# State space layer on one core: quarter turns by crossed half copies on ScalarE instead of TensorE products, and two banks for the input products

## The chip, the core and the metric

The kernel runs on one core of a Trainium2 chip. The metric is the device time of one execution in microseconds (us), the median over several runs. The engines are TensorE (PE, with its weight loads PEld), VectorE (DVE), ScalarE (ACT), GpSimd (POOL) and SyncE (SP), which issues most transfers. TensorE writes to eight PSUM banks of 128 x 512 numbers.

## The reference

The network is four layers on 512 tokens of width 1024: an S5 state space layer with a gated output, stick-breaking attention, a Mamba-2 layer and differential attention, with gated feed-forward blocks after the first two. The change touches only the S5 layer. Cut to what matters:

```python
def s5_mixer(xn, w_in, ..., w_glu):
    u = xn @ w_in
    a_bar = exp(lam * dt)                       # complex, 64 groups x 64 states
    b_bar = ((a_bar - 1) / lam) * b_mat         # complex
    # state: h[t] = a_bar * h[t-1] + b_bar u[t];  output y[t] = Re(c_mat h[t])
    y = y + d_skip * u
    val, gate = split(gelu(y) @ w_glu)
    return val * sigmoid(gate)
```

## The kernel before

The 64 groups are worked in eight rounds q = 0 to 7 of eight groups. The 512 tokens are 64 blocks of eight. Inside a block the output comes from a small table `Mt`. From block to block goes a complex state, with the real parts of 64 states in partitions 0 to 63 (`LOW`) and the imaginary parts in 64 to 127 (`UP`). The complex factor is split into a real decay (`rho`) and a rotation. A round turns its input by cosine and sine (`rot`), runs a real scan over 64 blocks, and turns the result back. Such a turn is x*cos + x'*sin, where x' is x with the halves crossed and one of them negated: the quarter turn.

The steps of one round, and who does them:

- `inB` and `inC` (`combine`, L2087, DVE): the tables `Bp` and `CA`, in three operations each, two rounds ahead.
- `turnB` (`turn_b_pe`, L2105): eight transposes of `Bp`; ACT copies them to `BT`.
- `near` (`near_pe`, L2124; `near_act`, L2135): products for `Mt`, copied by ACT to `ksb` and sent through DRAM.
- `drive` (`drive_pe`, L2170): eight products of `BT` with the input blocks `U` into bank 6. ACT (`drive_act`, L2205) makes sine and cosine in three activations, copies the bank to `V`, and then makes the angles of the next round in eight short ones (`angles_act`, L2184).
- `swap` (`swap_pe`, L2240): one product of `V` with the 128 x 128 matrix `mturn` into bank 7, the quarter turn of the input.
- `scan` (`scan_dve`, L2246): bank 7 times sine, `V` times cosine, their sum, and the scan into `Ss`. The scan of round q+1 overwrites `Ss`, so it waits until `read` of round q is done (the wait on `Yp`).
- `state` (`state_pe`, L2264; `state_dve`, L2270): the quarter turn of `Ss` as a product with `turn` into bank 0, then bank 0 times sine into `H` and `Ss` times cosine in place. From round 5 on (`APART`) DVE adds both.
- `read` (`read_pe`, L2288): the output, 24 products of 64 or 63 columns up to round 4 and 16 from round 5. ACT copies the bank to `Y` (`read_act`, L2304), SP stores it.

A float32 product is worked in two passes, so the trace shows twice as many matmuls. The order of the steps is one written list, `s5_order()`, which each engine walks in its own stream; semaphores hold the streams together, and an engine never passes an instruction that waits. Around the rounds stand the last input products (`dense`, `half`), the activations and gelu of `post`, and the first products of the gate (`glu`, `early`, `third`).

Of the kernel before, what the change touches and what calls it, by code (L numbers as in the profile page):

```python
# [8 lines left out]
P = 128  # L9
# [7 lines left out]
NC = 64  # L17
# [24 lines left out]
for _name, _w in PARAMS:  # L42
# [3 lines left out]

CONSTS = [("ones", 128), ("sel", 32), ("spread", 128), ("ident", 128), ("ntri", 128), ("nones", 128),
          ("upper", 128), ("slower", 128), ("nupper", 128), ("low", 128), ("alibi", 512)]
S5_CONSTS = [("turn", 128), ("mturn", 128), ("count", 64)]
CCOL = {}  # L50
_n = 0
for _name, _w in CONSTS:
# [25 lines left out]


def s5_constants():  # L80
    turn = np.zeros((P, P))
    turn[np.arange(64) + 64, np.arange(64)] = -1.0
    turn[np.arange(64), np.arange(64) + 64] = 1.0
    count = np.broadcast_to(np.arange(64.0)[None, :], (P, 64))
    return np.concatenate([turn, -turn, count], axis=1).astype(np.float32)

# [9 lines left out]
def s5_order():  # L98


    posts = {3: "0a 1a", 4: "2a 3a"}
    out = [("dense", 0), ("use", 0), ("dense", 1), ("use", 1), ("load", 0), ("prep", 4),
           ("dense", 2), ("use", 2),
           ("load", 1), ("prep", 5), ("dense", 3), ("use", 3), ("prep", 6), ("dense", 4), ("inB", 0), ("turnB", 0),
           ("use", 4), ("dense", 5), ("prep", 7), ("drive", 0), ("inC", 0), ("near", 0), ("loadbc", 3), ("inB", 1),
           ("use", 5), ("turnB", 1), ("swap", 0), ("inC", 1), ("dense", 6), ("near", 1)]
    for q in range(8):
        if q < 4:
            out.append(("loadbc", q + 4))
        if q < 6:  # L110
            out.append(("load", q + 2))
        if q < 7:
            out.append(("drive", q + 1))
        if q == 6:
            out.append(("splithigh", 0))
        out.append(("scan", q))
        if q < 6:
            out.append(("inB", q + 2))
        if q == 0:
            out.append(("use", 6))  # L120
        if q == 6:
            out += [("postc", 0), ("postc", 1), ("posta", 4), ("posta", 5)]
        if q == 7:
            out += [("postb", 2), ("postb", 3)]
        if q == 5:
            out.append(("early", 0))
        out.append(("state", q))
        if q == 0:
            out.append(("dense", 7))
        if q in (2, 3):  # L130
            out.append(("half", q - 2))
        if q == 5:
            out.append(("early", 1))
        if q < 6:
            out.append(("turnB", q + 2))
        if q < 7:
            out.append(("swap", q + 1))
        if q == 4:
            out += [("postb", 0), ("postb", 1)]
        if q < 6:  # L140
            out.append(("inC", q + 2))
        if q == 3:
            out.append(("use", 7))
        if q == 7:
            out.append(("glu", 0))
        out.append(("read", q))
        if q < 6:
            out.append(("near", q + 2))
        for s in posts.get(q, "").split():
            out.append(("post" + s[1], int(s[0])))  # L150
    return out + [("splitlow", 0), ("postc", 2), ("postc", 3), ("glu", 1), ("third", 0), ("third", 1), ("postb", 4),
                  ("postb", 5), ("postc", 4), ("postc", 5), ("posta", 6), ("posta", 7), ("glu", 2), ("glu", 3),
                  ("third", 2), ("third", 3), ("postb", 6), ("postc", 6), ("glu", 4), ("glu", 5), ("third", 4),
                  ("third", 5), ("postb", 7), ("postc", 7), ("glu", 6), ("third", 6), ("glu", 7)]
# [1808 lines left out]
W = NQ  # L1963
# [204 lines left out]


def drive_pe(K, pe, q):  # L2170
    take(pe, 6, ("V", q + 1))
    pe.wait_ge("BT", 2 * q + 2)
    pe.wait_ge(f"ul{q % 3}", 128 * (q // 3 + 1))
    for i in range(8):
        mm = pe.e.matmul(K.bank[6][:, i * NC:(i + 1) * NC], K.BT[q % 2][:, i, :], K.U[q % 3][:, i, :], start=(i == 0),
                         stop=True, skip_group_check=True)
    mm.then_inc(K.S["Vp"], 1)

# [26 lines left out]
def drive_act(K, act, q):  # L2205
    c, s = K.rot[q % 2][:, 0], K.rot[q % 2][:, 1]
    act.wait_ge("trig", q + 1)
    act.other("sin")
    act.e.activation(s, K.rsc[:, :, :], ACT.Sin, scale=-6.283185).then_inc(K.S["rot"], 1)
    act.e.activation(c, K.rsc[:, :, :], ACT.Abs, scale=6.283185).then_inc(K.S["rot"], 1)  # L2210
    act.wait_ge("rot", 4 * q + 2)
    act.wait_ge("prep", 2)
    act.e.activation(c, c, ACT.Sin, scale=-1.0, bias=K.quarter[:, :]).then_inc(K.S["rot"], 1)
    act.wait_ge("Vp", q + 1)
    act.wait_ge("vr", q - 1)
    act.e.activation(flat(K.V[q % 2]), K.bank[6][:, :], ACT.Copy).then_inc(K.S["V"], 1)


def rho_act(K, act, q):
# [17 lines left out]
                               op1=ALU.subtract).then_inc(K.S["trig"], 1)  # L2237


def swap_pe(K, pe, q):  # L2240
    take(pe, 7, ("vr0", q + 1))
    pe.wait_ge("V", q + 1)
    pe.e.matmul(K.bank[7][:, :], K.five("mturn"), flat(K.V[q % 2]), start=True, stop=True).then_inc(K.S["turned"], 1)


def scan_dve(K, dve, q):  # L2246
    c, s, V, e = K.rot[q % 2][:, 0], K.rot[q % 2][:, 1], K.V[q % 2], dve.e
    dve.wait_ge("turned", 2 * q + 1)
    dve.wait_ge("rot", 4 * q + 1)
    dve.wait_ge("S", q)  # L2250
    e.tensor_tensor(K.vr[:, :, :], K.bank[7][:, :].rearrange("p (g c) -> p g c", g=W), s, ALU.mult).then_inc(
        K.S["vr0"], 1)
    dve.wait_ge("rot", 4 * q + 3)
    own(K, dve, "dve", e.tensor_tensor(V[:, :, :], V[:, :, :], c, ALU.mult))
    dve.wait_ge("vr0", q + 1)
    e.tensor_tensor(K.vr[:, :, :], K.vr[:, :, :], V[:, :, :], ALU.add).then_inc(K.S["vr"], 1)
    dve.wait_ge("rot", 4 * q + 4)
    dve.wait_ge("vr", q + 1)
    dve.wait_ge("H", q)
    dve.wait_ge("Yp", min(q, APART))  # L2260
    e.tensor_tensor_scan(flat(K.Ss), flat(K.rho), flat(K.vr), 0.0, ALU.mult, ALU.add).then_inc(K.S["S"], 1)


def state_pe(K, pe, q):  # L2264
    take(pe, 0, ("H0", q + 1))
    pe.wait_ge("S", q + 1)
    pe.e.matmul(K.bank[0][:, :], K.five("turn"), flat(K.Ss), start=True, stop=True).then_inc(K.S["turned"], 1)


def state_dve(K, dve, q):  # L2270


    c, s, S, H, e, n = K.rot[q % 2][:, 0], K.rot[q % 2][:, 1], K.Ss, K.H, dve.e, NC - 1
    b = K.bank[0][:, :].rearrange("p (g c) -> p g c", g=W)
    dve.wait_ge("Yp", q)
    if q == APART:
        e.memset(H[:, :, 0:1], 0.0).then_inc(K.S["dve"], dve.up())
    dve.wait_ge("turned", 2 * q + 2)
    e.tensor_tensor(H[:, :, 1:NC], b[:, :, 0:n], s[:, :, 0:n], ALU.mult).then_inc(K.S["H0"], 1)
    if q < APART:  # L2280
        e.tensor_tensor(S[:, :, 0:n], S[:, :, 0:n], c[:, :, 0:n], ALU.mult).then_inc(K.S["H"], 1)
        return
    own(K, dve, "dve", e.tensor_tensor(S[:, :, 0:n], S[:, :, 0:n], c[:, :, 0:n], ALU.mult))
    dve.wait_ge("H0", q + 1)
    e.tensor_tensor(H[:, :, 1:NC], H[:, :, 1:NC], S[:, :, 0:n], ALU.add).then_inc(K.S["H"], 1)
# [110 lines left out]
def s5_pe(K, pe):  # L2396
# [6 lines left out]
    for what, q in S5_ORDER:  # L2403
        if what == "dense" and 1 < q < 7:
            product(K, pe, "a_w_in", q, FIRST[q], x, ("us", q + 1))
        elif what == "half":
            product_half(K, pe, "a_w_in", 7, FIRST[7], x, ("us", 8), q)
        elif what == "drive":
            drive_pe(K, pe, q)
        elif what == "swap":  # L2410
            swap_pe(K, pe, q)
        elif what == "state":
            state_pe(K, pe, q)
        elif what == "read":
            read_pe(K, pe, q)
        elif what == "turnB":
            turn_b_pe(K, pe, q)
        elif what == "near":
            near_pe(K, pe, q)
        elif what in ("glu", "early"):  # L2420
            next(glu)
        elif what == "third":
            next(third)
# [14 lines left out]
def s5_act(K, act):  # L2438
# [13 lines left out]
    for what, q in S5_ORDER:  # L2452
# [6 lines left out]
        elif what == "drive":  # L2459
# [2 lines left out]
                rho_act(K, act, 0)  # L2462
            if q < 7:
                angles_act(K, act, q + 1)
        elif what == "state" and q < 7:
            rho_act(K, act, q + 1)
        elif what == "read":
            read_act(K, act, q)
        elif what == "turnB":
            if q == 0:  # L2470
                split_hi(K, act, done("a_w_in", 5) + LA)
            turn_b_act(K, act, q)
            if q >= 2:
                round_act(K, act, q)
        elif what == "near":
            near_act(K, act, q)
        elif what == "postb":
            post_act(K, act, q)
            if q == 1:
                act.other("sin")  # L2480
# [704 lines left out]
```

## Time and profile before

| | us |
|---|---|
| median of 3 runs | 2043.66 |
| lowest and highest run | 2043.35, 2044.16 |
| the profiled execution's own time | 2039.99 |
| its span in the trace | 2038.2 |

```profile
span 2038.2 us, 24989 instructions
PE 1974.3 (97%) x9428; PEld 1562.9 (77%) x9428; DVE 1379.2 (68%) x2045; ACT 865.4 (42%) x1342; POOL 253.2 (12%) x231
PE   7899999999999999999999999899999999999997
PEclk9899999999999999999999999999999999999999
PE 78%; DVE 13%; ACT 4%; issue 3%; DMA 1%; SPq 0%; DVEq 0%; ACTq 0%
```

The second line has the busy time of each engine and its share of the span. The next two cut the span into 40 slices of 51 us: tenths of busy TensorE, and tenths of the full clock that TensorE was granted. The last line is the chain that ended last, by engine. The S5 rounds lie between about 60 and 176 us, in the second to fourth slice.

### The profile page before, as it was taken

How to read it: one execution, taken by the hardware profiler on the slowest of the kernel's cores; microseconds unless marked ns; L12 is line 12 of the kernel's file. 1: busy time of each engine (PE TensorE's matmuls, PEld its weight loads, DVE VectorE, ACT ScalarE, POOL GpSimd, SP SyncE). 2: the span in 40 equal slices, each digit the busy share in tenths (PEclk: the TensorE clock that was granted, in tenths of full speed). 3: DMA queues.
4: the chain of work that ended last, by engine and by line, in shares of the span. 5: the costliest groups of instructions: out<-in, count | busy, mean ns of one | idle time of the engine just before them, and what ended most of it. 6: DMA issues, size and time to landing. Idle time of an engine off the chain costs nothing.

```text
span 2038.2 us, 24989 instructions
## 1 busy us (share of the span) xinstructions
PE 1974.3 (97%) x9428; PEld 1562.9 (77%) x9428; DVE 1379.2 (68%) x2045; ACT 865.4 (42%) x1342; POOL 253.2 (12%) x231
## 2 busy tenths in 40 slices
PE   7899999999999999999999999899999999999997
PEld 5787888888888776788888887677777777876665
DVE  7996477536645449757635654878888888437986
ACT  5565243222234348643222323444443444236773
POOL 3040100000010000010000001224333332000002
PEclk9899999999999999999999999999999999999999
DMA  7455322232233220032233223211222223322012
GB/s 225 108 135 151 104 83 101 84 115 94 85 102 104 93 83 11 2 109 86 85 107 107 93 78 93 83 63 51 79 79 77 78 63 98 98 79 74 29 32 78
DMA packets 79623, 178.33 MB, mean 87 GB/s; under 512 B 17680, under 2 KB 31248, under 8 KB 79504
## 3 DMA queue, kind: packets, MB, share of 16 engines
q1 hardware_dynamic: 75792, 169.92, 26.7%
q0 software_dynamic: 3424, 6.23, 1.3%
q8 instruction: 75, 1.23, 0.2%
q10 hardware_dynamic: 288, 0.59, 0.1%
q14 instruction: 44, 0.36, 0.1%
HBM read 169.43 MB, written 7.27 MB: 87 GB/s over the span
## 4 chain that ended last, share of the span: by engine, by line
PE 78%; DVE 13%; ACT 4%; issue 3%; DMA 1%; SPq 0%; DVEq 0%; ACTq 0%
PE psum L430 19%; PE psum L433 19%; PE psum L431 19%; DVE wl L401 2%; PE psum L855 1%; PE psum L856 1%; PE psum L857 1%; PE psum L471 1%; PE psum L474 1%; PE psum L472 1%; PE psum L452 1%; PE psum L455 1%; PE psum L453 1%; PE psum L1700 1%; PE psum L2613 1%
## 5 line engine op out<-in xcount | busy, mean ns | idle before, releaser
L401 DVE TENSOR_TENSOR wl<-raw,wh 128x1024 fp32r<-128x1024 f32 (+3 forms) x337 | 390.6, 1161 | 329.9 <-ACT wh L390 329.4
L430 PE MATMUL psum<-xh,wh 128*128 128x512 f32 x1368 | 542.4, 396 | 0.1
L433 PE MATMUL psum<-xh,wl 128*128 128x512 f32 x1368 | 533.4, 390 | 1.3 <-DVE wl L401 1.3
L431 PE MATMUL psum<-xl,wh 128*128 128x512 f32 x1368 | 532.8, 389 | 0.0
L390 ACT ACTIVATE wh<-raw 128x1024 fp32r<-128x1024 f32 (+3 forms) x337 | 315.5, 938 | 282.8 <-PE psum L433 178.8
L430 PEld LDWEIGHTS psum<-xh,wh 128*128 128x128 f32 x1368 | 257.3, 188 | 61.7 <-issue 5.5
L433 PEld LDWEIGHTS psum<-xh,wl 128*128 128x128 f32 x1368 | 257.0, 188 | 56.8 <-DVE wl L401 2.9
L431 PEld LDWEIGHTS psum<-xl,wh 128*128 128x128 f32 x1368 | 257.2, 188 | 55.3 <-issue 2.8
L578 POOL TENSOR_TENSOR rs<-rs,sq 128x512 f32<-128x512 f32 x41 | 54.2, 1323 | 1086.6 <-ACT sq L563 1086.5
L430 PE MATMUL psum<-fh,wh 128*128 128x512 f32 x352 | 136.9, 389 | 0.0
L431 PE MATMUL psum<-fl,wh 128*128 128x512 f32 x352 | 136.9, 389 | 0.0
L433 PE MATMUL psum<-fh,wl 128*128 128x512 f32 x352 | 136.9, 389 | 0.0
L675 DVE TENSOR_TENSOR h<-h,psum 128x512 f32<-128x512 f32 x88 | 60.2, 684 | 70.4 <-PE psum L433 68.0
L471 PE MATMUL psum<-xh,wh 128*128 128x512 f32 x160 | 66.6, 416 | 13.3 <-ACT wh L390 11.0
L431 PEld LDWEIGHTS psum<-fl,wh 128*128 128x128 f32 x352 | 66.1, 188 | 13.8
L430 PEld LDWEIGHTS psum<-fh,wh 128*128 128x128 f32 x352 | 66.1, 188 | 13.7
L433 PEld LDWEIGHTS psum<-fh,wl 128*128 128x128 f32 x352 | 66.1, 188 | 13.6
L541 ACT ACTIVATE xh<-h,par 128x512 fp32r<-128x512 f32 x64 | 44.1, 716 | 64.1 <-DVE h L675 55.3
L1661 ACT ACTIVATE mE<-psum 128x384 f32<-128x384 f32 x32 | 15.7, 490 | 112.8 <-DVE mE L1652 112.8
L474 PE MATMUL psum<-xh,wl 128*128 128x512 f32 x160 | 62.8, 392 | 0.0
L472 PE MATMUL psum<-xl,wh 128*128 128x512 f32 x160 | 62.6, 391 | 0.0
L727 ACT ACTIVATE ny<-ny 128x512 f32<-128x512 f32 x22 | 13.9, 632 | 110.3 <-DVE ny L764 110.3
(499 smaller groups left out, 3365.7 us busy)
## 6 DMA issues: line engine op xcount, KB each, us to landing
raw<-d_w SPq DMA_DIRECT2D x224, 512.0 KB, 3.5
raw<-d_w SPq DMA_DIRECT2D x32, 384.0 KB, 3.1
raw<-d_w SPq DMA_DIRECT2D x48, 256.0 KB, 2.6
raw<-d_w SPq DMA_DIRECT2D x32, 320.0 KB, 2.9
Mt<-d_kd SPq DMA_DIRECT2D x64, 64.0 KB, 2.4
bc<-d_bc SPq DMA_DIRECT2D x8, 256.0 KB, 3.4
d_ud<-ust SPq DMA_DIRECT2D x8, 256.0 KB, 3.3
U<-d_ud POOLq DMA_DIRECT2D x64, 32.0 KB, 3.0
```

Of the source, the lines that this page charges most:

```text
L390: act.e.activation(K.wh[n % NH][:, 0:COLS[n]], K.raw[n % RAW][:, 0:COLS[n]], ACT.Copy).then_inc(K.S["hi"], 1)
L401: dve.e.tensor_tensor(K.wl[n % NH][:, 0:COLS[n]], K.raw[n % RAW][:, 0:COLS[n]], K.wh[n % NH][:, 0:COLS[n]].bitcast(F32), ALU.subtract).the ...
L430: pe.e.matmul(b[:, :], WH[:, o:o + P], XH, start=(k == k0), stop=False)
L431: pe.e.matmul(b[:, :], WH[:, o:o + P], XL, start=False, stop=False)
L433: mm = pe.e.matmul(b[:, :], WL[:, o:o + P], XH, start=False, stop=(k == k1 - 1))
L452: pe.e.matmul(b[:, :], WH[:, o:o + P], XH, start=(k == 0), stop=False)
L471: pe.e.matmul(b[:, :], WH[:, o:o + P], XH, start=(k == 0), stop=False)
L472: pe.e.matmul(b[:, :], WH[:, o:o + P], XL, start=False, stop=False)
L474: mm = pe.e.matmul(b[:, :], WL[:, o:o + P], XH, start=False, stop=(k == 7))
L541: act.e.activation(K.xh[:, k, :], K.h[:, k, :], ACT.Copy, scale=K.par(gain, k)).then_inc(K.S["xh"], 1)
L578: pool.e.tensor_tensor(K.acc[:, :], K.acc[:, :], K.sq[k % 2][:, :], ALU.add).then_inc(K.S["acc"], 1)
L675: dve.e.tensor_tensor(K.h[:, m, :], K.h[:, m, :], K.bank[bank][:, :], ALU.add).then_inc(K.S[signal], 1)
```

## The change

The constants `turn` and `mturn`, the functions `swap_pe` and `state_pe`, and the step `swap` are gone. ACT makes both quarter turns: it copies each half of the partitions to the other half, one of the two with scale -1. The input product goes to bank 6 in even rounds and bank 7 in odd ones. DVE now reads the input product itself from its bank (times cosine) and the turned copy in `V` (times sine). The turned state is put into the same buffer `V`, which is free by then.

```diff
 def drive_pe(K, pe, q):
-    take(pe, 6, ("V", q + 1))
+    bank = 6 + q % 2
+    take(pe, bank, ("vr0", 2 * q + 1))
...
 def drive_act(K, act, q):
...
     act.wait_ge("Vp", q + 1)
-    act.wait_ge("vr", q - 1)
-    act.e.activation(flat(K.V[q % 2]), K.bank[6][:, :], ACT.Copy).then_inc(K.S["V"], 1)
+    act.wait_ge("H0", q - 1)
+    V, b = flat(K.V[q % 2]), K.bank[6 + q % 2]
+    act.e.activation(V[LOW, :], b[UP, :], ACT.Copy).then_inc(K.S["V"], 1)
+    act.e.activation(V[UP, :], b[LOW, :], ACT.Copy, scale=-1.0).then_inc(K.S["V"], 1)
+
+def state_act(K, act, q):
+    act.wait_ge("S", q + 1)
+    S, turned = flat(K.Ss), flat(K.V[q % 2])
+    act.e.activation(turned[LOW, :], S[UP, :], ACT.Copy, scale=-1.0).then_inc(K.S["turned"], 1)
+    act.e.activation(turned[UP, :], S[LOW, :], ACT.Copy).then_inc(K.S["turned"], 1)
...
-def swap_pe(K, pe, q):
-    take(pe, 7, ("vr0", q + 1))
-    pe.wait_ge("V", q + 1)
-    pe.e.matmul(K.bank[7][:, :], K.five("mturn"), flat(K.V[q % 2]), start=True, stop=True).then_inc(K.S["turned"], 1)
...
 def scan_dve(K, dve, q):
-    dve.wait_ge("turned", 2 * q + 1)
+    dve.wait_ge("Vp", q + 1)
+    dve.wait_ge("rot", 4 * q + 3)
+    dve.wait_ge("S", q)
+    e.tensor_tensor(K.vr[:, :, :], K.bank[6 + q % 2][:, :].rearrange("p (g c) -> p g c", g=W), c,
+                    ALU.mult).then_inc(K.S["vr0"], 1)
+    dve.wait_ge("V", 2 * q + 2)
     dve.wait_ge("rot", 4 * q + 1)
-    dve.wait_ge("S", q)
-    e.tensor_tensor(K.vr[:, :, :], K.bank[7][:, :].rearrange("p (g c) -> p g c", g=W), s, ALU.mult).then_inc(
-        K.S["vr0"], 1)
-    dve.wait_ge("rot", 4 * q + 3)
-    own(K, dve, "dve", e.tensor_tensor(V[:, :, :], V[:, :, :], c, ALU.mult))
-    dve.wait_ge("vr0", q + 1)
+    e.tensor_tensor(V[:, :, :], V[:, :, :], s, ALU.mult).then_inc(K.S["vr0"], 1)
+    dve.wait_ge("vr0", 2 * q + 2)
...
-def state_pe(K, pe, q):
-    take(pe, 0, ("H0", q + 1))
-    pe.wait_ge("S", q + 1)
-    pe.e.matmul(K.bank[0][:, :], K.five("turn"), flat(K.Ss), start=True, stop=True).then_inc(K.S["turned"], 1)
...
     dve.wait_ge("turned", 2 * q + 2)
-    e.tensor_tensor(H[:, :, 1:NC], b[:, :, 0:n], s[:, :, 0:n], ALU.mult).then_inc(K.S["H0"], 1)
+    e.tensor_tensor(H[:, :, 1:NC], K.V[q % 2][:, :, 0:n], s[:, :, 0:n], ALU.mult).then_inc(K.S["H0"], 1)
...
-        elif what == "state" and q < 7:
-            rho_act(K, act, q + 1)
+        elif what == "state":
+            state_act(K, act, q)
+            if q < 7:
+                rho_act(K, act, q + 1)
```

ACT's stream in round 2 of the kernel before, from the copies to `ksb` of round 3 on (`rot` is sine and cosine, `sq` the angles of the round after next):

```order
L2141 ACTIVATE ksb<-psum 16x512 x2
L2209 ACTIVATE rot<-sq 128x512
L2210 ACTIVATE rot<-sq 128x512
L2213 ACTIVATE rot<-rot,quarter 128x512
L2216 ACTIVATE V<-psum 128x512
L2192 ACTIVATE sq<-five,tau 128x64 x8
L2223 ACTIVATE rho<-s5small 128x8x63
```

The same place in the changed kernel (`xs` is the state `Ss`):

```order
L2135 ACTIVATE ksb<-psum 16x512 x2
L2204 ACTIVATE rot<-sq 128x512
L2205 ACTIVATE rot<-sq 128x512
L2208 ACTIVATE rot<-rot,quarter 128x512
L2212 ACTIVATE V<-psum 64x512
L2213 ACTIVATE V<-psum 64x512
L2187 ACTIVATE sq<-five,tau 128x64 x8
L2220 ACTIVATE V<-xs 64x512
L2221 ACTIVATE V<-xs 64x512
L2228 ACTIVATE rho<-s5small 128x8x63
```

One copy has become two, and the two copies of the state stand behind the eight angle activations.

TensorE's stream in round 1 of the kernel before, from the last product of `read` of round 0 (L2298) through `near`, `drive`, `state`, `turnB` and `swap` to the first of `read` of round 1:

```order
L2298 MATMUL psum<-xs,CA 128x63
L2130 MATMUL psum<-CA,Bp 16x128 x8
L2175 MATMUL psum<-U,BT 128x64 x8
L2267 MATMUL psum<-xs,five 128x512
L2112 MATMUL psum<-con,Bp 128x128 x8
L2243 MATMUL psum<-V,five 128x512
L2295 MATMUL psum<-U,Mt 128x64
```

The same place in the changed kernel:

```order
L2291 MATMUL psum<-xs,CA 128x63
L2124 MATMUL psum<-CA,Bp 16x128 x8
L2170 MATMUL psum<-U,BT 128x64 x8
L2106 MATMUL psum<-con,Bp 128x128 x8
L2288 MATMUL psum<-U,Mt 128x64
```

The two products of 512 columns, `state` and `swap`, are gone; nothing else moved. DVE's stream has the same operations in the same order.

## Rows read from the trace of the kernel before

**Rows 1.** TensorE in time, round 2: start us, us, engine, line, operation, form, count.

```profile
105.30 1.50 PE L2130 MATMUL psum<-CA,Bp 128*16 128x128 f32 x16
106.73 2.00 PE L2175 MATMUL psum<-U,BT 128*128 128x64 f32 x16
108.56 1.08 PE L2267 MATMUL psum<-xs,five 128*128 128x512 f32 x2
...
113.11 1.02 PE L2243 MATMUL psum<-V,five 128*128 128x512 f32 x2
113.97 0.33 PE L2295 MATMUL psum<-U,Mt 128*128 128x64 f32 x2
...
119.37 1.50 PE L2130 MATMUL psum<-CA,Bp 128*16 128x128 f32 x16
```

**Rows 2.** VectorE in time, round 2: scan, H, next scan.

```profile
105.50 1.23 DVE L2261 TENSOR_TENSOR_SCAN xs<-rho,sq 128x512 f32<-128x512 f32 x1 [1.55 <-PE psum L2298]
...
110.16 0.68 DVE L2279 TENSOR_TENSOR H<-psum,rot 128x504 f32<-128x504 f32 x1
...
119.94 1.22 DVE L2261 TENSOR_TENSOR_SCAN xs<-rho,sq 128x512 f32<-128x512 f32 x1 [2.06 <-PE psum L2298]
```

**Rows 3.** ScalarE in time, round 2.

```profile
106.90 1.20 ACT L2141 ACTIVATE ksb<-psum 16x512 f32<-16x512 f32 x2 [0.89 <-PE psum L2130]
108.00 0.61 ACT L2209 ACTIVATE rot<-sq 128x512 f32<-128x512 f32 x1
...
109.91 0.60 ACT L2216 ACTIVATE V<-psum 128x512 f32<-128x512 f32 x1
110.41 2.01 ACT L2192 ACTIVATE sq<-five,tau 128x64 f32<-128x64 f32 x8
```

**Rows 4.** ScalarE in time, rounds 0, 5, 6 and 7.

```profile
82.09 0.61 ACT L2223 ACTIVATE rho<-s5small 128x504 f32<-128x504 f32 x1
...
148.42 1.28 ACT L2209 ACT_TABLE_LOAD   x1
...
163.17 1.05 ACT L390 ACTIVATE wh<-raw 128x1024 fp32r<-128x1024 f32 x1
164.11 0.61 ACT L2223 ACTIVATE rho<-s5small 128x504 f32<-128x504 f32 x1
...
169.17 0.60 ACT L2308 ACTIVATE Y<-psum 128x512 f32<-128x512 f32 x1 [4.45 <-PE psum L2300]
...
172.92 0.63 ACT L2352 ACTIVATE xh<-py 128x512 fp32r<-128x512 f32 x1
```

**Rows 5.** TensorE in time, rounds 0 and 1.

```profile
78.34 1.08 PE L2267 MATMUL psum<-xs,five 128*128 128x512 f32 x2
79.62 1.09 PE L2112 MATMUL psum<-con,Bp 128*128 128x128 f32 x8 [0.20 <-DVE Bp L2102]
...
81.44 0.41 PE L2295 MATMUL psum<-U,Mt 128*128 128x64 f32 x2
...
88.89 1.87 PE L2130 MATMUL psum<-CA,Bp 128*16 128x128 f32 x16 [1.91 <-DVE CA L2102]
90.69 3.68 PE L2175 MATMUL psum<-U,BT 128*128 128x64 f32 x16
```

**Rows 6.** Stretches: us, busy by engine (count), granted clock, DMA share, GB/s.

```profile
66.00:69.00 3.00, 2.88 (x11) 2.36 (x11) 3.00 (x4) 1.72 (x4) 0.00 (x0) 0.50 0.16 27
69.50:88.00 18.50, 17.28 (x117) 14.09 (x115) 15.92 (x18) 9.23 (x21) 0.46 (x1) 1.00 0.60 162
90.00:100.00 10.00, 9.95 (x34) 6.87 (x33) 9.80 (x11) 7.72 (x18) 1.71 (x4) 0.50 0.47 95
101.00:175.00 74.00, 68.74 (x518) 58.02 (x516) 68.23 (x81) 47.45 (x97) 23.26 (x44) 1.00 0.57 136
```

**Rows 7.** TensorE in time, after read of rounds 4 and 7.

```profile
145.61 1.50 PE L2130 MATMUL psum<-CA,Bp 128*16 128x128 f32 x16
...
175.97 0.48 PE L2383 MATMUL psum<-xl,wh 128*128 128x512 f32 x1
```

More of the change, by code:

```diff
@@ L48 @@
           ("upper", 128), ("slower", 128), ("nupper", 128), ("low", 128), ("alibi", 512)]
-S5_CONSTS = [("turn", 128), ("mturn", 128), ("count", 64)]
+S5_CONSTS = [("count", 64)]
 CCOL = {}
@@ L80, in s5_constants @@
 def s5_constants():
[L81 to L85, printed above, removed]
+    return np.broadcast_to(np.arange(64.0)[None, :], (P, 64)).astype(np.float32)
 def pieces(k0, k1):
@@ L105, in s5_order @@
            ("use", 4), ("dense", 5), ("prep", 7), ("drive", 0), ("inC", 0), ("near", 0), ("loadbc", 3), ("inB", 1),
-           ("use", 5), ("turnB", 1), ("swap", 0), ("inC", 1), ("dense", 6), ("near", 1)]
+           ("use", 5), ("turnB", 1), ("inC", 1), ("dense", 6), ("near", 1)]
     for q in range(8):
@@ L135, in s5_order @@
             out.append(("turnB", q + 2))
-        if q < 7:
-            out.append(("swap", q + 1))
         if q == 4:
@@ L2174, in drive_pe @@
     for i in range(8):
-        mm = pe.e.matmul(K.bank[6][:, i * NC:(i + 1) * NC], K.BT[q % 2][:, i, :], K.U[q % 3][:, i, :], start=(i == 0),
+        mm = pe.e.matmul(K.bank[bank][:, i * NC:(i + 1) * NC], K.BT[q % 2][:, i, :], K.U[q % 3][:, i, :], start=(i == 0),
                          stop=True, skip_group_check=True)
@@ L2261, in scan_dve @@
     e.tensor_tensor_scan(flat(K.Ss), flat(K.rho), flat(K.vr), 0.0, ALU.mult, ALU.add).then_inc(K.S["S"], 1)
-def state_pe(K, pe, q):
-    take(pe, 0, ("H0", q + 1))
-    pe.wait_ge("S", q + 1)
-    pe.e.matmul(K.bank[0][:, :], K.five("turn"), flat(K.Ss), start=True, stop=True).then_inc(K.S["turned"], 1)
 def state_dve(K, dve, q):
     c, s, S, H, e, n = K.rot[q % 2][:, 0], K.rot[q % 2][:, 1], K.Ss, K.H, dve.e, NC - 1
-    b = K.bank[0][:, :].rearrange("p (g c) -> p g c", g=W)
     dve.wait_ge("Yp", q)
@@ L2409, in s5_pe @@
             drive_pe(K, pe, q)
[L2410 to L2413, printed above, removed]
         elif what == "read":
```

## The prediction

> **What bounds the kernel now.** Over the whole span TensorE is 97% busy, but what the change is worth is decided in the S5 rounds, so I read the timelines of three engines there, then the granted clock. TensorE first [rows 1]. In round 2 nothing on it waits: `near` starts at 105.30, right behind `read` of round 1, and the next `near` at 119.37, a period of 14.07 us: 1.43 for `near`, 1.83 for `drive`, the state product, twelve matmuls of the last input product, the transposes to 113.11, the swap product, and 5.40 for `read` (113.97 to 119.37). VectorE [rows 2] has slack: its next scan stands 2.06 us for `read`. ScalarE [rows 3] is idle for several us of a round, and looks free by its busy time. But it is a queue in order, and where it has work is what counts: `ksb` can start only behind `near`, at 106.90, sine and cosine follow at 108.00, the copy of `V` at 109.91, and eight angle activations from 110.41 to 112.3. VectorE took the turned state for `H` at 110.16, that is, before ScalarE had even begun the angles. In the later rounds VectorE and TensorE alternate as the bound: from `near` at 119.37 to the one at 145.61 there are two rounds in 26.24 us, and to the end of the last `read` at 175.97 another three in 30.36 us [rows 1, 7].
>
> **What goes.** Eight state and eight swap products. In round 2 they hold TensorE 0.9 us each [rows 1]: from 108.56 to about 109.5, and from 113.11 to 113.97. All of it is on the path in rounds 2 and 3, so their removal alone would give 2 x 1.8 = 3.6 us there, and some 4 us more in the stretch from 90 to 100 us, where they run at half clock [rows 6]. In later rounds they are shadowed by VectorE. DVE keeps its operations, and the second bank takes away a wait that cost nothing; both at 0 (between -0.3 and +0.3 in all: `H` now reads a copy and not a bank).
>
> **What is added.** ScalarE has three more activations a round: `V` twice instead of once, and two copies of the state. What does a copy of 64 partitions x 512 take? No row has one. From below: 16 partitions x 512 take 0.55 each (1.10 from 106.90 to 108.00 for two), so fewer partitions save nothing. From above: the three activations of sine and cosine, one of them with a bias operand, take 1.91 together (108.00 to 109.91), 0.64 each. The copy of `V` has a pitch of 0.50 (109.91 to 110.41) [rows 3]. I take 0.52, and 1.05 for a pair. The Trainium skill ("ScalarE: Activation LUTs", What ACT_TABLE_LOAD costs) gives an activation with immediate scale 186 ns + 0.833 ns an element along the free dimension, less 93 ns of overlap; that would be 0.52 for 512, and speaks likewise against half the partitions being half the time.
>
> **Where it stands.** The copies of the state are queued behind the angles. Counted from the end of `read` of the round before: `near` and its hand-over 1.6, `ksb` 1.1, sine and cosine 1.9, two copies of `V` 1.0, angles 1.9, two copies of the state 1.05, hand-over 0.1: the turned state is there after 8.7 us. Behind it on VectorE wait `H` and the cosine product (0.6 each and 0.1, so 1.3), and behind these `read`, which TensorE cannot pass. The round thus becomes 8.7 + 1.3 + 5.4 = 15.4 us. Before, `H` stood 4.9 us behind the end of `read`. Each round's `read` lets `near` start, `near` lets `ksb` start: it is a loop, and its length is paid in every round. TensorE's own work in round 2 is now 12.3 us, and so it is idle for 3 us ahead of `read`, in rounds without input product for over 5.
>
> **At full clock.** Round 0: the angles end at 82.1 [rows 4]. The first swap product, at half clock, is gone ahead of the rest (-0.8), the second copy of `V` adds 0.5, the state's copies 1.05, `H` and cosine 1.3 with hand-over: `read` starts at 84.3, not 81.44 [rows 5]. It ends at 89.7, which coincides with the tables `CA` (88.89 before, now 0.8 later). Rounds 1 to 4 at 15.4 end at 105.1, 120.5, 135.9, 151.3, against 105.30, 119.37, ... 145.61. Round 5 has a table load of 1.28 ahead of its sine [rows 4] and from here `H` takes three operations (2.1) and `read` 16 products instead of 24 (3.6): 8.7 + 1.3 + 2.15 + 3.6 = 15.75. Round 6 has no angles but a weight copy, 0.95 to the next start [rows 4]: 13.5. Round 7: between the copy `Y` at 169.17 and the two state copies stand a table load and four activations of gelu up to 173.5 [rows 4], 4.45 with the hand-over, so 4.45 + 1.05 + 2.25 + 3.6 = 11.35. The last `read` ends at 191.9 instead of 175.97 [rows 7]: **+16 us**. What follows (store of `Y`, gelu, gate) starts from there in both kernels, so the shift stays to the end.
>
> **The clock.** It makes this worse. At 88.89 TensorE had stood 1.91 us for `CA` [rows 5], and from 90 to 100 the granted clock was 0.50, 1.2 GHz, although TensorE was busy for 9.95 of these 10 us [rows 6]; `near`, `drive` and the state product did not bring it back, and it rose only after transposes and the swap product. After the first idle stretch (66 to 69) it rose as soon as the 512-column swap product ran. From 101 to 175 TensorE was idle for 5.3 us in all, and the clock was 1.00. In the changed kernel the idle stretches are 1.9 and 3.8 us before `read` of round 0 (79.6 and 84.3 are their ends) and 3 to 5 us in later rounds, and the products that stood at the return of the clock are just those removed. What is left between two idle stretches is `read`, `near` and `drive`, the kinds that left it low. `drive` took 3.47 at half clock (90.69 to 94.16) and 1.83 at full [rows 1, 5], a factor 1.9. At that factor `near` is 2.7, `read` 10.2 and the short `read` 6.8. A round at half clock: `drive` ends 6.2 after the last `read` and now holds up the copies of `V` (5.8 otherwise), so `V` 7.3, angles 9.2, state copies 10.3, `H` and cosine 11.7, `read` 21.9.
>
> **The sum.** Round 0 ends at 84.3 + 10.2 = 94.5; round 1 +21.9 = 116.4. Round 2 has the input product (5.2 at half clock), which I take to restore the clock for its `read`: 2.7 + 3.5 + 5.2 + 1.1 + 5.4 = 17.9, 134.3. Round 3 goes at full clock up to 3 us of idle and reads mostly at half: 10.0 + 9.6 = 19.6, 153.9. Round 4 21.9, 175.8 (145.61 before: +30). Round 5: 10.35 + 1.3 + 2.15 + 6.8 = 20.6, 196.4. Round 6: 18.4, 214.8. Round 7: 4.45 + 1.05 + 2.25 + 6.8 = 14.6, 229.4 (175.97 before): **+53 us**. The profiled execution took 2039.99 in all, 3.7 below the median of the runs. 2040.0 + 53 + 3.7 gives **2096**. Its own bounds: with one more `read` at half clock, 0.6 for each copy and a slow start of the gate products 2110; with rounds 2 and 3 wholly at full clock and one further return 2083.
>
> **Rivals.**
> 1. *The queue alone*: the clock stays up. +16, 2060. For it: 101 to 175 at 1.00 though TensorE waited 5.3 us in it. Against: 1.91 us was enough once, and here it is 3 and more in each round. 12%.
> 2. *Each `read` brings the clock back within itself*: a low spell as short as the first, which covers 66 to 69 and is over at 69.5 [rows 6], costs half of its 3.5 us, 1.75, in eight rounds: 16 + 14 = +30, 2074. Against it stand the 10 us with three kinds of busy matmuls. 20%. The Trainium skill ("TensorE: Matmul & The Clock Gate", What's actually happening) says that the throttled state is the default and that activity releases it. By that rule a `read` of many back-to-back products should release it, and the time would be this rival's; the trace agrees at 66 to 69.5, not at 90 to 100.
> 3. *Not slower*: if the state copies ran while VectorE is at the tables `Bp` (3.5 us between scan and `H`), they would be hidden, and the freed TensorE time would be won: 3.6 in rounds 2 and 3 and 2 to 4 at 90 to 100, about -6, 2038. The place is ScalarE's queue between scan and `H`, and the deciding point is whether the angles are done when the scan ends, at 106.7; they end at 112.3 [rows 2, 3], 5.6 us late. With the copies partly hidden in some rounds it would come out even. 6%.
> My forecast has 58%, and 4% is for more than 2110.
>
> **Range and chances.** What a measurement can tell from no change is 0.2%, 4 us. Range 2057 to 2110: it holds rivals 1 and 2 and the forecast. Faster 0.03, within 0.2% 0.04, slower 0.93.
>
> **What would show it.** Right: in VectorE's waits a new row, `H` for ScalarE's copy of `xs`, some 3 us a round; state copies right behind the eight angles; TensorE idle ahead of each `read` for `H`; the last `read` ends near 229; granted clock 0.50 in most of 83 to 125 and 145 to 229; behind it the same distances as before. Wrong: a clock of 1.00 there (2060), `H` not waiting (not slower), half copies of 0.3 (6 us less), or a `drive` row of 1.9 where the clock is low.

## The result and the profile after

The changed kernel takes 2103.53 us (median of 4 runs, 2100.57 to 2104.97), the kernel before on the same chip 2043.91 (4 runs, 2043.35 to 2048.07). The ratio is 1.0273, 95% interval 1.0241 to 1.0305: it is slower by 2.7%. Forecast were 2096, with a range of 2057 to 2110. The profiled execution took 2104.97 in all, 65.0 more than that of the kernel before.

The page of the changed kernel:

```profile
span 2103.2 us, 24934 instructions
PE 2007.9 (95%) x9396; PEld 1601.9 (76%) x9396; DVE 1379.8 (66%) x2045; ACT 882.1 (42%) x1366; POOL 253.2 (12%) x231
PE   7887799999999999999999999999999999999997
PEclk9665699999999999999999999999999999999999
```

TensorE has 32 matmuls fewer and is nevertheless busy for 33.6 us more (2007.9 against 1974.3). So each takes longer, and the digits of the clock say where: 6, 6, 5, 6 in the second to fifth slice, which held a 9 or an 8 before. Behind them these digits are the same.

The waits between 80 and 240 us: engine, line, what it waited for; us in total, times, longest.

```profile
DVE H L2272 <- ACT V L2221: 48.9, 8, 8.6
...
PE psum L2288 <- DVE H L2278: 19.8, 3, 7.6
...
PE psum L2288 <- DVE xs L2274: 14.1, 4, 4.5
```

The first row has no counterpart before. VectorE waits eight times, once a round, for the second copy of the state (L2221), and TensorE behind it for VectorE (19.8 in rounds 5 to 7, 14.1 in rounds 1 to 4).

ScalarE in time, round 1, the answer to [rows 3]: start us, us, engine, line, operation, form, count, idle before.

```profile
100.94 0.59 ACT L2212 ACTIVATE V<-psum 64x512 f32<-64x512 f32 x1 [0.55 <-PE psum L2170]
101.56 0.59 ACT L2213 ACTIVATE V<-psum 64x512 f32<-64x512 f32 x1
102.17 2.02 ACT L2187 ACTIVATE sq<-five,tau 128x64 f32<-128x64 f32 x8
104.21 0.63 ACT L2220 ACTIVATE V<-xs 64x512 f32<-64x512 f32 x1
104.86 0.63 ACT L2221 ACTIVATE V<-xs 64x512 f32<-64x512 f32 x1
105.52 0.62 ACT L2228 ACTIVATE rho<-s5small 128x504 f32<-128x504 f32 x1
```

The queue is as forecast: the state copies stand right behind the eight angle activations, and `V` waits 0.55 for a `drive` at half clock. Not as forecast is the distance from one half copy to the next: 0.62 (100.94 to 101.56) and 0.61 for the input, 0.65 and 0.66 for the state, so 1.23 and 1.31 for a pair instead of 1.05.

VectorE in the same round, the answer to [rows 2], and in the last round:

```profile
105.53 0.68 DVE L2272 TENSOR_TENSOR H<-V,rot 128x504 f32<-128x504 f32 x1 [5.71 <-ACT V L2221]
...
228.64 0.68 DVE L2272 TENSOR_TENSOR H<-V,rot 128x504 f32<-128x504 f32 x1 [8.60 <-ACT V L2221]
```

TensorE in time, the answer to [rows 1, 5, 7]: the starts of `near` (L2124), of `read` (L2288) and of `drive` (L2170) in the rounds of interest.

```profile
84.17 0.66 PE L2288 MATMUL psum<-U,Mt 128*128 128x64 f32 x2 [3.04 <-DVE H L2272]
94.57 2.72 PE L2124 MATMUL psum<-CA,Bp 128*16 128x128 f32 x16
...
107.06 0.66 PE L2288 MATMUL psum<-U,Mt 128*128 128x64 f32 x2 [4.45 <-DVE xs L2274]
117.46 2.62 PE L2124 MATMUL psum<-CA,Bp 128*16 128x128 f32 x16
120.01 2.00 PE L2170 MATMUL psum<-U,BT 128*128 128x64 f32 x16
...
129.33 0.41 PE L2288 MATMUL psum<-U,Mt 128*128 128x64 f32 x2 [3.62 <-DVE xs L2274]
139.03 2.72 PE L2124 MATMUL psum<-CA,Bp 128*16 128x128 f32 x16
...
237.72 0.77 PE L2376 MATMUL psum<-xl,wh 128*128 128x512 f32 x1
```

And stretches, the answer to [rows 6]: us, busy by engine (PE, PEld, DVE, ACT, POOL), granted clock, DMA share, GB/s.

```profile
82.00:118.00 36.00, 29.38 (x139) 27.71 (x140) 21.69 (x24) 14.51 (x30) 4.16 (x8) 0.50 0.33 77
118.00:122.00 4.00, 4.00 (x32) 3.25 (x31) 3.85 (x4) 1.96 (x5) 3.91 (x8) 0.77 0.44 94
122.00:130.00 8.00, 4.38 (x27) 3.62 (x26) 2.81 (x4) 7.81 (x18) 0.26 (x1) 1.00 0.52 107
130.00:146.00 16.00, 16.00 (x78) 14.81 (x78) 10.25 (x11) 4.13 (x7) 5.28 (x10) 0.50 0.26 61
...
194.00:242.00 48.00, 33.29 (x142) 30.31 (x143) 24.39 (x33) 18.58 (x30) 3.25 (x6) 0.50 0.31 73
```

From 82 to 118 us TensorE ran at 1.2 GHz throughout. Look at the fourth row beside the third: TensorE stood 3.62 us ahead of the `read` at 129.33, and the clock is still 1.00 up to 130. Here it falls when `read` has just begun, and stays at 0.50 while TensorE is busy for 16.00 of 16.00 us.

The last `read` ends at 237.72, before at 175.97: 61.75 of the 65.0 us lie in the eight rounds. Of the other 3.3, 1.9 come just behind them, where the first products of the gate still run at half clock to about 242; the rest appears near 1700 us, far from anything the change touches.

### The profile page after: what moved, and what is told of

It is laid out like the page before. It is cut to its first block, busy times and chain, and to the rows that moved or that the text cites. A ratio compares the mean times of both kernels' runs of the same rounds, so it can differ in the third digit from the quotient of the medians.

```text
span 2103.2 us, 24934 instructions
## 1 busy us (share of the span) xinstructions
PE 2007.9 (95%) x9396; PEld 1601.9 (76%) x9396; DVE 1379.8 (66%) x2045; ACT 882.1 (42%) x1366; POOL 253.2 (12%) x231
## 3 DMA queue, kind: packets, MB, share of 16 engines
q8 instruction: 75, 1.23, 0.2%
## 4 chain that ended last, share of the span: by engine, by line
PE 79%; DVE 11%; ACT 6%; issue 3%; DMA 0%; POOL 0%; POOLq 0%; DVEq 0%; SPq 0%; ACTq 0%
PE psum L424 18%; PE psum L427 18%; PE psum L425 18%; DVE wl L395 2%; PE psum L465 1%; PE psum L468 1%; PE psum L466 1%; PE psum L849 1%; PE psum L851 1%; PE psum L850 1%; PE psum L2288 1%; PE psum L446 1%; PE psum L2124 1%; PE psum L449 1%; PE psum L447 1%
## 5 line engine op out<-in xcount | busy, mean ns | idle before, releaser
L425 PE MATMUL psum<-xl,wh 128*128 128x512 f32 x1368 | 533.0, 390 | 0.0
L2288 PE MATMUL psum<-U,Mt 128*128 128x64 f32 x128 | 39.5, 411 | 37.0 <-DVE H L2278 19.8
L2288 PEld LDWEIGHTS psum<-U,Mt 128*128 128x128 f32 x128 | 33.3, 319 | 39.6 <-issue 36.2
```

The costliest lines, as they stand in the source:

```text
L425: pe.e.matmul(b[:, :], WH[:, o:o + P], XL, start=False, stop=False)
L2288: pe.e.matmul(o, K.Mt[q % 2][:, i, :], K.U[q % 3][:, i, :], start=(i == 0), stop=False, skip_group_check=True)
```

## The experiments

The ratios are to the kernel before, run on the same chip. They are what is to be compared, since the median of the kernel before was 2045.7 in the first group (17 runs), 2044.83 in the second (17) and 2044.83 in the third (29). Single executions of one kernel spread by more than some of these differences: those of the kernel before in the third group lie between 2040.95 and 2057.76. The theory: the place of the state copies in ScalarE's queue lengthens each round, and the idle stretches this makes on TensorE lower its clock. The rivals: the queue alone, the clock by the products that are gone, or the input turn.

### The input turn alone

```diff
 # kernel before, and of the change only this; the state product stays
+    act.e.activation(V[LOW, :], b[UP, :], ACT.Copy).then_inc(K.S["V"], 1)
+    act.e.activation(V[UP, :], b[LOW, :], ACT.Copy, scale=-1.0).then_inc(K.S["V"], 1)
```

> The kernel before with one half of the change: the input's quarter turn is made by ScalarE's crossed half copies and two banks, the swap products are gone; the state's turn stays a product on TensorE. In round 7 VectorE also waits for the copies before it reads the bank. My theory (what costs is the state's copies queued behind the angles, and the low clock that follows from the idle time): H does not wait for ScalarE, and rounds 2 and 3, bound by TensorE, become about 0.9 us shorter each; but the swap products are also missing at 96 to 100 us, so the low clock may last into read of round 1, worth up to 6 us. About 2048, between 2040 and 2056. Rival (the crossed half copies themselves, or the loss of any 512-column product, make the loss): over 2070.

Measured: 2050.14 us (10 runs), ratio 1.0015 (0.9994 to 1.0035). VectorE never waits for ScalarE ahead of `H`. Of the whole loss of 2.7% the input turn has 0.15%, which its interval does not tell from nothing.

### The state turn alone

```diff
 # kernel before, and of the change only this; the swap product stays
+    act.e.activation(turned[LOW, :], S[UP, :], ACT.Copy, scale=-1.0).then_inc(K.S["pe"], 1)
+    act.e.activation(turned[UP, :], S[LOW, :], ACT.Copy).then_inc(K.S["pe"], 1)
```

> The kernel before with the other half of the change: the state's quarter turn is made by ScalarE behind the eight angle activations, as in the changed kernel; the input's turn stays a product with its one copy. Theory: H waits for ScalarE in every round, TensorE idles ahead of read. The queue alone would be +13 (2057); the swap products may bring the clock back in some rounds, so between 2057 and 2090, about 2072; most of the loss is here. Rival (the two halves of the change share the loss evenly): about 2070 here and in the input part alike.

Measured: 2097.55 us (4 runs), ratio 1.0250 (1.0228 to 1.0272). In its waits the row of the changed kernel stands again:

```profile
DVE H L2287 <- ACT V L2225: 42.4, 8, 8.6
```

The loss is in this half of the change. Its size was missed (2057 to 2090 expected): I had given the swap products, which stay here, part of the clock. The clock is 0.70 from 100 to 140 us and 0.70 from 140 to 180 with them, so that they do not keep it up.

### The state copies ahead of the sines

```diff
         elif what == "drive":
+            if q:
+                state_act(K, act, q - 1)
             drive_act(K, act, q)
...
         elif what == "state":
-            state_act(K, act, q)
```

> The changed kernel with the two state copies moved ahead of the next round's sine and cosine in ScalarE's queue (in round 7 ahead of the gelu). Same work on every engine. Theory (place in the queue): the copies are done about 4.1 us after the end of read, before VectorE comes to H at 4.9 us, so the wait of H for ScalarE falls from 49 us in all to under 10; the rounds are 12.5 to 14 us again and the clock is low only at 83 to 120 us. 2038 to 2055, about 2045. Rival (ScalarE's amount of work, or crossed copies being slow, binds): stays above 2085.

Measured: 2062.32 us (8 runs), ratio 1.0070 (1.0047 to 1.0092). The same copies in another place of the same queue give back 2.0% of the 2.7%, some 41 us; the only other difference is one more wait of VectorE in round 7, for the copies of `V`. The waits of `H` for ScalarE fall from 48.9 to 3.8 us in all, as expected, but the time missed its range of 2038 to 2055. ScalarE and then VectorE in the same round:

```profile
95.39 0.63 ACT L2220 ACTIVATE V<-xs 64x512 f32<-64x512 f32 x1
96.04 0.63 ACT L2221 ACTIVATE V<-xs 64x512 f32<-64x512 f32 x1
96.69 0.63 ACT L2204 ACTIVATE rot<-sq 128x512 f32<-128x512 f32 x1
```

```profile
95.54 1.23 DVE L2096 TENSOR_TENSOR Bp<-Bp,Bs 128x1024 f32<-128x1024 f32 x1
96.70 0.68 DVE L2274 TENSOR_TENSOR H<-V,rot 128x504 f32<-128x504 f32 x1
```

The copies end at 96.67, VectorE is at `Bp` until 96.70: here they are hidden, and `H` follows without a wait. With what is left of the loss stands a low clock: 0.53 from 86 to 100, 0.50 from 137 to 160 and 0.52 from 170 to 191. The middle one begins behind a stretch in which the freed TensorE stands for VectorE's tables:

```profile
137.29 1.97 PE L2106 MATMUL psum<-con,Bp 128*128 128x128 f32 x8 [2.93 <-DVE Bp L2096]
```

### TensorE's idle time filled, queue as changed

```diff
+def fill_pe(K, pe, n):
+    for _ in range(n):
+        pe.e.matmul(K.bank[0][:, :], K.con("ident"), K.con("alibi"), start=True, stop=True)
...
         elif what == "read":
+            fill_pe(K, pe, (6, 10, 5, 5, 10, 12, 12, 12)[q])     # second kernel: (4, 6, 3, 3, 6, 7, 6, 7)
             read_pe(K, pe, q)
```

Both are the changed kernel with products ahead of `read` whose result is not used; the second has 42 instead of 72.

> The changed kernel, in which TensorE computes 72 unused 128x512 products of constants into bank 0 ahead of the eight reads (6, 10, 5, 5, 10, 12, 12, 12), where it stood idle; nothing reads them. It parts the two terms of my sum, the queue and the clock. Theory: H waits for ScalarE as before, but the granted clock is 1.00 in most of 83 to 200 us, read takes 5.4 and 3.6 us again, and of the 61 us some 18 to 22 are left: 2062 to 2070, about 2065. Rival (the low clock is a companion and costs little, the queue makes all of it): 2095 or more. Other rival (the fill is in the way): H comes first and read waits for the fill.

> As the filled kernel, with 42 unused products instead of 72 (4, 6, 3, 3, 6, 7, 6, 7 ahead of the eight reads): each of them is two passes and took 0.91 us, not 0.46, so that in the first filled kernel read waited for the fill (rounds of 16.7 to 20 us). Now the fill should end about when H is there. Theory: clock near 1.00 from 83 us on, rounds near 15.8 us (15.4 and 0.4 for copies of 0.62 to 0.65 instead of 0.52), 2062 to 2070, about 2066. Rival (the low clock costs little): 2085 or more.

Measured: 2084.47 (4 runs, ratio 1.0185, 1.0167 to 1.0203) and 2074.83 (4 runs, ratio 1.0143, 1.0108 to 1.0177). The first says little, by my own error: a product took 0.91 us and not the half of it, so `read` waited for them. The second, too, is 5 us above its range. In it `read` still waits for the products in rounds 0, 1 and 4 (`read` of round 0 starts at 86.97, in the changed kernel at 84.17; the other two rounds take 19.6 and 19.0 us); elsewhere they fit, as TensorE in time and a stretch of its columns show for round 2 and after:

```profile
112.00 1.50 PE L2124 MATMUL psum<-CA,Bp 128*16 128x128 f32 x16
...
118.98 2.74 PE L2283 MATMUL psum<-con 128*128 128x512 f32 x6
122.75 0.41 PE L2293 MATMUL psum<-U,Mt 128*128 128x64 f32 x2 [1.04 <-DVE xs L2274]
128.23 1.50 PE L2124 MATMUL psum<-CA,Bp 128*16 128x128 f32 x16
```

```profile
112.00:144.00 32.00, 29.91 (x210) 24.59 (x210) 23.59 (x25) 20.42 (x44) 9.49 (x18) 1.00 0.47 104
```

Three unused products fill 2.74 us of the idle time of round 2, and the clock is 1.00 from 112 to 144 (0.89 from 80 to 112 and from 144 to 200); the round takes 16.23 (112.00 to 128.23), in the changed kernel 21.57. With the queue unchanged and more work on TensorE the kernel becomes 1.3% faster by the ratios, some 27 us (28.7 by the medians). So about 27 of the 56 us of the loss (2.73% by the ratio) are the clock, and a round at full clock takes about what the prediction gave it, 15.4, and 0.44 for the longer copies.

### Whole copies instead of crossed halves

```diff
-    act.e.activation(turned[LOW, :], S[UP, :], ACT.Copy, scale=-1.0).then_inc(K.S["turned"], 1)
-    act.e.activation(turned[UP, :], S[LOW, :], ACT.Copy).then_inc(K.S["turned"], 1)
+    act.e.activation(turned, S, ACT.Copy).then_inc(K.S["turned"], 2)
```

and likewise for the input.

> The changed kernel with one copy of 128 partitions in place of each pair of crossed half copies, and no sign: the quarter turns are left out of the computation. It measures what the halves cost. The whole copy should take 0.50 to 0.54, the halves took 0.62 and 0.65 each, so each round's loop is 0.75 + 0.75 = 1.5 us shorter; in six rounds with the queue on the path 9 us, and with the clock unchanged 2092 to 2096, about 2094. Rival (a pair costs the same as a single copy, the halves run side by side): no change, 2103. Other rival (idle becomes short enough for the clock to stay up): under 2085.

Measured: 2085.97 us (4 runs), ratio 1.0194 (1.0167 to 1.0222), 0.8% or 16 us less than the changed kernel (17.6 by the medians). ScalarE in time:

```profile
99.20 0.60 ACT L2212 ACTIVATE V<-psum 128x512 f32<-128x512 f32 x1
99.70 2.00 ACT L2187 ACTIVATE sq<-five,tau 128x64 f32<-128x64 f32 x8
101.60 0.62 ACT L2219 ACTIVATE V<-xs 128x512 f32<-128x512 f32 x1
102.12 0.61 ACT L2226 ACTIVATE rho<-s5small 128x504 f32<-128x504 f32 x1
```

A whole copy holds the queue for 0.50 and 0.52, a pair of halves for 1.23 and 1.31: 1.5 us a round more for the pairs, in eight rounds 12 us. The other 4 to 6 come along with a higher clock, 0.971 over the span instead of 0.961; that it is their cause is not shown. I had expected a gain about half as large.

### A version without idle time

The remaining runs look for what the change can bring at best. The first three start from the kernel with the copies first. One of them moves the last input product, so that it stands where TensorE is idle in round 0 (ahead of `read`, as `half` does in rounds 2 and 3); the second adds 14 unused products behind `drive`; the third adds five more in round 1. The last two kernels are controls on the kernel before: the move alone, and two unused products alone, in the idle time at 86.98 to 88.89 [rows 5].

```diff
-        if q == 0:
-            out.append(("dense", 7))
...
         if q < 6:
             out.append(("inC", q + 2))
+        if q == 0:
+            out.append(("dense", 7))
...
         elif what == "scan":
+            fill_pe(K, pe, (2, 5, 0, 0, 3, 3, 4, 2)[q])          # the second kernel: 0 for the 5
```

> The changed kernel with the state copies ahead of the sine and cosine, and also the weight copy and split of round 0 (dense 7) moved behind the tables CA of round 2, so that VectorE need not wait for ScalarE's weight copy at 82 us and TensorE not for CA at 87 us. Theory (idle TensorE time is what lets the clock fall): read of round 0 is followed by near without a gap, and the low clock at 86 to 100 us is gone; round 4 still has its idle 3 us and the low clock behind it. 2040 to 2050. Rival (the idle piece ahead of read 0, 2 us for Bp, is enough): no gain over the kernel with the copies first alone.

> The kernel before this one with 14 unused products (2, 0, 0, 0, 3, 3, 4, 2) behind the drive of the rounds in which TensorE stood 2 to 4 us. Theory (with the copies first, only the clock is left of the loss): the granted clock is 1.00 from 70 us on, the last read ends near 165 us instead of 176, faster than the kernel before: 2028 to 2038, about 2033. Rival (fill gets in the way, or something else holds rounds 4 to 7): 2040 to 2050.

> The moved and filled kernel with five more unused products behind drive in round 1, where TensorE stood 4.77 us for Bp (90.21 to 94.98) and the granted clock was low from 91 to about 110. If idle stretches are what lowers the clock, it stays at 1.00 through rounds 1 and 2, near starts 9 to 10 us earlier from the third on, and the kernel takes 2036 to 2042, no slower than before and perhaps faster. If the low clock has another cause, it stays near 2048.

> The kernel before with one move alone: the last input product dense 7 goes behind the tables CA of round 2 in the written order, ahead of read of round 0. It is the control for the two kernels with that move. It delays H's partner products little, since TensorE has no spare time in round 0 here: expected within 4 us of the kernel before. If it is faster by over 4 us, the gain over the copies-first kernel came from the move and not from the copies; if it is slower by 5 or more, the move itself has cost the moved kernels what they miss.

> The kernel before, with two unused products (128x512, float32, 0.91 us each at full clock) in TensorE's queue ahead of near of the third round, where it stood 1.91 us for the tables CA (88.89) and the granted clock was 0.50 from 90 to about 99. Nothing else is changed. If the idle stretch is what lowers the clock: near, drive, state product, transposes and swap product from 88.89 take 7.5 us instead of 10, the clock is 1.00 from 90 to 100, and the kernel is 2 to 4 us faster (ratio 0.998 to 0.999). If the clock falls for another reason (the long run of 64-column products of read before it): same time, near still 1.87, drive 3.68.

| kernel | us (runs) | ratio to before, 95% |
|---|---|---|
| copies first (from above) | 2062.32 (8) | 1.0070 (1.0047 to 1.0092) |
| and last input product moved | 2056.46 (8) | 1.0051 (1.0032 to 1.0071) |
| and 14 unused products | 2048.57 (10) | 1.0019 (1.0002 to 1.0036) |
| and five more in round 1 | 2042.09 (12) | 0.9986 (0.9969 to 1.0003) |
| before, product moved | 2047.94 (12) | 1.0004 (0.9988 to 1.0021) |
| before, two unused products | 2043.12 (12) | 0.9980 (0.9961 to 0.9999) |

The kernels with the move (2040 to 2050 expected) and with 14 products (2028 to 2038) missed. The move left TensorE 1.96 us for `Bp` in round 0, and the `read` behind it ran at half clock still. The 14 products brought it back there, but made TensorE early one round later: it stood 4.77 us for `Bp` up to 94.98, and the clock was 0.50 from 94 to 110. In round 1 five more products fill just this stretch, and nothing else is changed. TensorE in time (the first, second, fourth and fifth `near` from there), and one stretch:

```profile
88.36 1.50 PE L2124 MATMUL psum<-CA,Bp 128*16 128x128 f32 x16
...
103.56 1.50 PE L2124 MATMUL psum<-CA,Bp 128*16 128x128 f32 x16
...
129.35 1.50 PE L2124 MATMUL psum<-CA,Bp 128*16 128x128 f32 x16
...
142.43 1.50 PE L2124 MATMUL psum<-CA,Bp 128*16 128x128 f32 x16
```

```profile
84.00:150.00 66.00, 64.29 (x480) 53.77 (x480) 63.01 (x70) 53.78 (x112) 25.25 (x48) 1.00 0.62 146
```

The clock is 1.00 up to 150, and the fifth `near` starts at 142.43, where the kernel before was at 145.61 [rows 7]. Not all of these 3.2 us are the removed products: in the control with the move alone this `near` starts at 143.78. In rounds 2 and 3, bound by TensorE before, two rounds take 25.79 us (103.56 to 129.35) instead of 28.13 (105.30 to 133.43), so 2.3 of the 3.6 us that the prediction saw there are real. From round 5 on more than that is lost again, with a low clock (0.67 from 150 to 160): the last `read` ends at 179.12, before at 175.97. The execution traced here took 2046.38, 4.3 above the median of this kernel, so it may show more of this loss than most. So with the copies in the right place and the idle time filled the change is even with the kernel before, and no version of it is shown to be faster. The control with the move alone is even as well (1.0004), as expected: it is not the move that costs.

The control with two products shows what a low clock is worth if something else is late:

```profile
88.26 1.50 PE L2130 MATMUL psum<-CA,Bp 128*16 128x128 f32 x16
...
95.62 1.72 PE L2112 MATMUL psum<-con,Bp 128*128 128x128 f32 x8 [2.38 <-DVE Bp L2102]
...
104.48 1.50 PE L2130 MATMUL psum<-CA,Bp 128*16 128x128 f32 x16
```

`near` now runs at full clock (1.50, before 1.87 [rows 5]), but the time is lost at the transposes, which wait 2.38 us for `Bp`. Behind that wait the clock is 0.50 again from 96 to 98. The round takes 16.22 instead of 16.41: of the 2 to 4 us that I had expected, full clock for `near` and `drive` gained 0.2. At the next `near` this kernel is 0.8 us ahead (104.48 against 105.30), and still so at the end of the last `read` (175.18 against 175.97). The ratio of 0.998 would be 4 us, and its interval goes from 0.2 to 8, so the median met my number, but not by what I had expected of the round; where more than 0.8 us should come from is not shown.

## Why the prediction was right, step by step

The side, the place in ScalarE's queue and the range held, and one step on the clock failed. The sum was 7.5 us short of the median, and part of that closeness is luck: the eight rounds came out 8.3 us longer than forecast and what follows them 3.3 longer (11.6 together), but the 3.7 that I had added because the profiled execution of the kernel before was faster than its median went the other way here, where the profiled execution was 1.4 slower than the median. (Also, 2040.0 + 53 + 3.7 is 2096.7, not 2096.) Ends of `read` in us (for round 0 before 88.89 less the idle 1.91, else the next start on TensorE, 158.06 and 169.49 from the same timeline of the kernel before), and what each round lost against the forecast:

| round | before | forecast | changed | longer than forecast by |
|---|---|---|---|---|
| 0 | 86.98 | 94.5 | 94.57 | 0.1 |
| 1 | 105.30 | 116.4 | 117.46 | 1.0 |
| 2 | 119.37 | 134.3 | 139.03 | 3.7 |
| 3 | 133.43 | 153.9 | 159.71 | 1.1 |
| 4 | 145.61 | 175.8 | 182.60 | 1.0 |
| 5 | 158.06 | 196.4 | 203.45 | 0.3 |
| 6 | 169.49 | 214.8 | 222.57 | 0.7 |
| 7 | 175.97 | 229.4 | 237.72 | 0.5 |

- **The queue** (state copies behind the angles, turned state after the loop through `near` and `ksb`): right. The order of the rows and the eight waits of `H` for L2221 are as named, and the place is shown by the experiment that moves only the copies. The waits are longer than the 3 us a round of the forecast (6.1 on average), since a part of them is clock.
- **A copy at 0.52, a pair at 1.05**: mis-sized. Measured 1.23 and 1.31, so 0.44 a round, and it stands in the loop of every round. The Trainium skill ("ScalarE: Activation LUTs", What ACT_TABLE_LOAD costs) gives figures from which 0.61 is an estimate for an activation of 512 elements with immediate scale and bias, and 0.52 where it overlaps with the one ahead of it; the whole copies agree with the 0.52 (0.50 and 0.52), the halves do not: they show 0.61 to 0.66, as if the overlap were missing. The bound I had written, 0.64 each, was the better value.
- **Rounds at half clock, 21.9**: right to 1.0. Round 1: first copy of `V` 6.37 behind the end of `read` (forecast 6.2, by `drive`), state copies done 10.96 behind it (10.3), `read` at 12.49 (11.7) for 10.40 (10.2). The longer copies are 0.44 of the miss.
- **The input product restores the clock for its `read` in round 2**: this step failed, and it is the largest term of the miss, 3.7. The clock had risen already at the end of `near` (2.62) and ahead of `drive` (2.00 at 120.01); the product ran at full clock, and behind it TensorE stood 3.62 us for the state: `read` took 9.70 (129.33 to 139.03) instead of 5.4. My sum filled the round with a product at half clock and so had no idle time in it, though my count at full clock had 3 us there, and with such an idle stretch I had let the clock fall in round 3.
- **Round 3, 10.0 + 9.6**: near in its sum (1.1) only because two errors cancel. The part ahead of `read` took 12.50, since `near` and `drive` ran at half clock and not at full (2.72 at 139.03), and `read` took 8.18, since the clock stayed at 1.00 for its first 2 us.
- **`near`, `drive` and `read` leave the clock low**: too strong. It rose during or behind them at about 120, 168 and 185. Rival 2 was right in that, but not in its price: the clock comes back, if at all, at the end of such a run, and the next idle stretch takes it again. Why it rises in one round and not in the next stays open: `near` in round 1 and round 2 follows a `read` of the same length.
- **4 us from the removed products at half clock, 90 to 100**: not to be had. The control with two products shows that `Bp` at 95.6 ends that stretch.
- **The same distances behind the last `read`**: nearly. 3.3 us more, of which 1.9 are with the gate's first products at half clock, which I had only in the upper bound.

**The rivals.** *The queue alone* (2060) is out: the kernel with 42 products is some 27 us faster with the queue as it is. How much the queue costs at full clock is not measured by itself, as the products that hold the clock also get in the way: that kernel stays 29 us (1.43%) behind the kernel before. An estimate: against 16.23 for an undisturbed round its rounds 1 and 4 are 3.4 and 2.8 too long, and `read` of round 0 starts 2.8 late, 9 us together, which leaves some 20, near the 16 of the forecast and eight times 0.44 for the copies. *Each `read` brings the clock back* (2074) is out by its time and by the `read` rows: 10.40 in rounds 0 and 1. *Not slower* had the right place: the hidden copies are real, once they stand ahead of the sines. It was out for the reason given, the angles ended too late.

## What to carry to other kernels

An operation that is moved to an engine with idle time is worth what its place in that engine's queue makes of it: follow the queue from the last release, not the busy share. The same two copies behind thirteen other activations cost 41 us more than in front of them. And a gap that opens on TensorE costs twice, since the work behind it may run at half clock: after the removal of products look for what else is late there (here `Bp`, `CA` and the state), because freed time that turns into waiting can be worth less than nothing.

## What the runs showed of the hardware

- A copy of 64 partitions x 512 to the other half of the partitions holds ScalarE's queue for 0.62 (from PSUM) and 0.65 (from SBUF), a whole 128 x 512 copy for 0.50 and 0.52. Whether the crossing or the smaller number of partitions does it was not separated.
- Where TensorE's clock falls differs. In the changed kernel it was 1.00 from 122 to 130, with 3.62 us of idle in it, and 0.50 from 130 on, with the work behind. In the idle stretches from 167.7 to 172.2 and from 188.9 to 196.5 it fell while TensorE still stood, at about 171 and 192. Two stretches of the first of them (columns as above):

```profile
170.00:171.00 1.00, 0.00 (x0) 0.00 (x0) 0.34 (x1) 0.97 (x2) 0.00 (x0) 1.00 0.70 152
171.50:172.00 0.50, 0.00 (x0) 0.00 (x0) 0.50 (x2) 0.50 (x2) 0.00 (x0) 0.50 0.00 0
```

- It fell after or in idle stretches of 1.62, 1.91, 1.96, 2.93, 3.62 and 4.77 us, and in the kernel with five more products after one of 1.03 (151.48), while the same 1.03 (156.15) in the kernel with 14, and 1.44 at 172.41 in the kernel before, left it up; the length of the last stretch alone does not decide. Once low, it stayed at 0.50 for 36 us and more (82 to 118), in which TensorE was busy for 29.38, mostly with products of 64 and 63 columns. The Trainium skill ("TensorE: Matmul & The Clock Gate", What's actually happening) has activity release the clock; the rise at 120 behind 10.40 us of `read` fits, the 16.00 of 16.00 busy microseconds at 0.50 from 130 to 146 do not.
- Unused work made kernels faster three times: 42 products gave 1.3%, 14 gave 7.9 us and five 6.5 by the medians (0.32% and 0.33% by the ratios, whose intervals overlap by a little).
